# Residual additions moved from TensorE products to VectorE in a two-stack transformer kernel

## What was changed

The residual products, their constant and their places in the norms and between the gate products are gone, and the down products start their banks. VectorE adds half of each bank to `x` as the bank completes, ScalarE squares `x` after each addition.

```diff
@@ scalar, norm
-                    if i < PIECES - 1:
-                        act.wait_ge(dn_bank, (summed - 3) * (PIECES - 1) + i + 1)
-                    else:
-                        act.wait_ge(dn_done, (summed + 1) * FT)
-                    nc.scalar.activation(nsq[:, k, :], ps[:, i, :].rearrange("p (a t) -> p a t", t=T), ACT.Square,
-                                         scale=0.5).then_inc(norm_sq, 1)
+                    act.wait_ge(halved, (summed - 3) * PIECES + i + 1)
+                    nc.scalar.activation(nsq[:, k, :], x[:, k, :], ACT.Square).then_inc(norm_sq, 1)
@@ vector
-            def half_to_x(key):
+            def onto_x(call):
 
                 for b in range(PIECES):
-                    dve.wait_ge(norm_sq, PIECES * n_id[key] + b + 1)
-                    nc.vector.tensor_scalar(x[:, 2 * b:2 * b + 2, :], ps[:, b, :].rearrange("p (a t) -> p a t", t=T),
-                                            0.5, None, ALU.mult).then_inc(resid, 1)
+                    xx = x[:, 2 * b:2 * b + 2, :]
+                    if b < PIECES - 1:
+                        dve.wait_ge(dn_bank, (call - 3) * (PIECES - 1) + b + 1)
+                    else:
+                        dve.wait_ge(dn_done, (call + 1) * FT)
+                    nc.vector.scalar_tensor_tensor(xx, ps[:, b, :].rearrange("p (a t) -> p a t", t=T), 0.5, xx,
+                                                   ALU.mult, ALU.add).then_inc(halved, 1)
...
+                onto_x(3 + 2 * l)
                 rest_t(0)
-                half_to_x(("mix", l, 0))
-                dve.wait_ge(resid, PIECES * (3 * l + 1))
+                dve.wait_ge(halved, PIECES * (2 * l + 1))
                 norm_split(("mix", l, 0), x, None, per_channel("mix", l))
...
                 if l + 1 < LAYERS:
                     rest_a(5 + 2 * l, 0)
-                half_to_x(("ffn1", l + 1, 0) if l + 1 < LAYERS else ("final", 0, 0))
-                dve.wait_ge(resid, PIECES * (3 * l + 3))
+                onto_x(4 + 2 * l)
+                dve.wait_ge(halved, PIECES * (2 * l + 2))
@@ tensor
-            def norm_residual(key, call, pieces, tokens, spread, after):
-
-                norm_sums(key, lambda i: residual(call, pieces[i]))
-                residual(call, tokens)
-                norm_tokens(key)
-                residual(call, spread)
-                norm_spread(key)
-                residual(call, after)
...
-                                           start=(f == 0 and n % 2 == 0 and call < 3), stop=(f == FT - 1))
+                                           start=(f == 0 and n % 2 == 0),
+                                           stop=(f == FT - 1))
...
                 gate_up(0)
-                residual(call, last)
                 gate_up(1)
...
-                    norm_residual(("ffn1", l, 0), 3, [(), (0, 1), (2, 3), (4, 5)], (6,), (7,), ())
+                    norm(("ffn1", l, 0))
                     ffn(3, ("ffn1", l, 0))
                 else:
-                    norm_residual(("ffn1", l, 0), 5, [(), (), (), ()], (0,), (1,), (2, 3, 4))
-                    ffn(5, ("ffn1", l, 0), last=(5, 6, 7))
+                    norm(("ffn1", l, 0))
+                    ffn(5, ("ffn1", l, 0))
...
-                norm_residual(("ffn2", l, 0), 4 + 2 * l, [(), (), (), (0, 1)], (2,), (3,), (4, 5))
-                ffn(4 + 2 * l, ("ffn2", l, 0), last=(6, 7))
+                norm(("ffn2", l, 0))
+                ffn(4 + 2 * l, ("ffn2", l, 0))
```

More of the change, by code:

```diff
@@ L88 @@
 LEVELS = [2, 4, 8, 16, 32]
-C2, C2_N = spans([("ident", P), ("fold", STRIP), ("ones", P), ("eps_rms", 1), ("one", 1), ("twice", P), ("headones", P), ("headsum", QT * 8), ("headrow", QT * P),
+C2, C2_N = spans([("ident", P), ("fold", STRIP), ("ones", P), ("eps_rms", 1), ("one", 1), ("headones", P), ("headsum", QT * 8), ("headrow", QT * P),
                   ("restart", T), ("strict", CHUNK), ("incl", CHUNK), ("low1", CHUNK), ("up1", CHUNK),
@@ L150, in constants @@
     fold = np.tile(np.eye(STRIP), (STRIPS, 1))
-    c2 = dict(ident=np.eye(P), twice=2.0 * np.eye(P), fold=fold, ones=np.ones((P, P)), headones=two, headsum=headsum.reshape(P, -1),
+    c2 = dict(ident=np.eye(P), fold=fold, ones=np.ones((P, P)), headones=two, headsum=headsum.reshape(P, -1),
               headrow=headrow.reshape(P, -1),
@@ L353, in program @@
             sem(n) for n in ("gu_done", "dn_done", "sg_ready", "hid_mul", "hid_rounded", "hid_ready", "ffn_out"))
+        halved = sem("halved")
         gate_summed, up_summed = sem("gate_summed"), sem("up_summed")
@@ L1381, in rounds @@
                         round_a(4 + 2 * l, 0)
-                norm(("ffn2", l, 0), x[:, :, :], ready=3 * l + 1, between=rounds)
+                norm(("ffn2", l, 0), x[:, :, :], ready=l, between=rounds)
                 round_h(split_id[("ffn2", l, 0)])
@@ L2137, in _ @@
                         .then_inc(resid, 1)
-                dve.wait_ge(resid, PIECES * (3 * l + 2))
+                dve.wait_ge(resid, PIECES * (l + 1))
                 norm_split(("ffn2", l, 0), x, 4 + 2 * l, per_channel("ffn2", l))
@@ L2199, in ada_turn, with norm_sums @@
                 mm.then_inc(ada_turned, 1)
-            def norm_sums(key, before=None):
+            def norm_sums(key):
                 n, bank = n_id[key], norm_bank(key)
@@ L2206, in norm_sums @@
                 for k in range(KD):
-                    if before is not None and k % (KD // PIECES) == 0:
-                        before(k * PIECES // KD)
                     strip = slice(k % STRIPS * STRIP, (k % STRIPS + 1) * STRIP)
@@ L2319, in wide_gate_up, with ffn @@
                 return mm
-            def ffn(call, key, beside=None, last=()):
+            def ffn(call, key, beside=None):
                 c0, d0 = chunk0[f"ffn{call}"], call * FT
```

## What the kernel has to compute

```python
for l in range(2):
    x = x + 0.5 * ffn(rmsnorm(x, ffn1_norm[l]))     # calls 3 and 5
    x = x + mix(rmsnorm(x, mix_norm[l]))            # two linear-attention branches
    x = x + 0.5 * ffn(rmsnorm(x, ffn2_norm[l]))     # calls 4 and 6
out = rmsnorm(x, final_norm)
```

## The kernel as it stood

| | |
|---|---|
| time, median of 3 runs | 2412.64 us (2412.21 to 2414.31) |
| span of the profiled execution | 2409.9 us |
| TensorE (PE) busy | 2313.2 us, 96% |
| VectorE (DVE) busy | 1495.0 us, 62% |
| ScalarE (ACT) busy | 1056.7 us, 44% |
| mean granted TensorE clock | 0.989 |
| granted clock, 1001 to 1004 and 1004 to 1007 us (first ffn1 norm) | 0.50 and 0.52 |
| granted clock, 1007 to 1010 us | 1.00 |
| residual products | 64 records, median 379 ns |

### Its profile

One profiled execution on the slowest core, in us unless ns is written; L12 is line 12 of the kernel. 1 busy time (PEld: TensorE's weight loads), 2 busy tenths in 40 slices (PEclk: granted clock), 3 DMA queues, 4 the chain that ended last, 5 costly groups with the idle time before them and its releaser, 6 DMA issues.

```text
span 2409.9 us, 47516 instructions
## 1 busy us (share of the span) xinstructions
PE 2313.2 (96%) x19232; PEld 2062.4 (86%) x19232; DVE 1495.0 (62%) x2371; ACT 1056.7 (44%) x1653; POOL 300.0 (12%) x242
## 2 busy tenths in 40 slices
PE   7989999999999899899999999999999999999998
PEld 4757899999867799799898889899899988989997
DVE  3255466656536766676667554766766667655765
ACT  3255553544336433433355524433433455435333
POOL 0000000100000000000015427000000035345000
PEclk9999999999999999999999999999999998999999
DMA  7365544454336554355342214654454341225442
GB/s 296 123 229 210 218 165 178 182 184 175 122 142 228 212 187 183 111 200 187 135 157 89 90 71 150 226 186 186 163 183 183 114 140 71 89 73 206 186 183 104
DMA packets 65657, 392.53 MB, mean 163 GB/s; under 512 B 7280, under 2 KB 7536, under 8 KB 28144
## 3 DMA queue, kind: packets, MB, share of 16 engines
q1 hardware_dynamic: 64224, 383.81, 43.2%
q10 hardware_dynamic: 1008, 5.17, 0.6%
q0 software_dynamic: 288, 1.57, 0.2%
HBM read 389.48 MB, written 1.05 MB: 162 GB/s over the span
## 4 chain that ended last, share of the span: by engine, by line
PE 83%; DVE 7%; issue 3%; ACT 2%; POOL 2%; DMA 1%; SPq 0%; DVEq 0%; POOLq 0%; ACTq 0%
PE ps L2315 19%; PE ps L2317 10%; PE ps L2263 8%; PE ps L2264 8%; PE ps L2265 8%; PE ps L2269 4%; PE ps L2274 4%; PE ps L2270 4%; PE ps L2400 3%; PE ps L2826 3%; POOL t_lo L687 2%; PE ps L2967 1%; PE ps L2415 1%; DMA work<-in_wa 1%; DVE work L1588 1%
## 5 line engine op out<-in xcount | busy, mean ns | idle before, releaser
L2315 PE MATMUL ps<-h_parts,w_hi 128*128 128x512 f32 x2000 | 712.0, 398 | 1.6 <-DVE w_lo L1479 1.6
L2317 PE MATMUL ps<-h_parts,w_lo 128*128 128x256 f32 x2000 | 561.7, 281 | 0.0
L2315 PEld LDWEIGHTS ps<-h_parts,w_hi 128*128 128x128 f32 x2000 | 376.0, 188 | 89.4 <-DVE w_lo L1479 2.4
L2317 PEld LDWEIGHTS ps<-h_parts,w_lo 128*128 128x128 f32 x2000 | 378.0, 189 | 0.0
L1479 DVE TENSOR_TENSOR w_lo<-ring_a,w_hi 128x1024 fp32r<-128x1024 f32 x308 | 363.0, 1219 | 13.2 <-ACT w_hi L781 13.0
L2263 PE MATMUL ps<-hid_hi,d_hi 128*128 128x256 f32 x1232 | 349.0, 283 | 0.0
L2264 PE MATMUL ps<-hid_lo,d_hi 128*128 128x256 f32 x1232 | 348.8, 283 | 0.0
L2265 PE MATMUL ps<-hid_hi,d_lo 128*128 128x256 f32 x1232 | 348.6, 283 | 0.0
L814 ACT ACTIVATE sg<-sg 128x256 f32<-128x256 f32 x130 | 54.4, 418 | 649.8 <-DVE sg L1534 649.8
L781 ACT CAST w_hi<-ring_a 128x1024 fp32r<-128x1024 f32 x308 | 305.7, 1041 | 9.3 <-DMA ring_a<-in_wa 9.3
L1534 DVE TENSOR_REDUCE sg<-ps 128x256 f32<-128x512 f32 x130 | 89.8, 691 | 300.6 <-PE ps L2317 300.6
(11 more groups left out here) (391 smaller groups left out, 3853.3 us busy)
## 6 DMA issues: line engine op xcount, KB each, us to landing
ring_a<-in_wa SPq DMA_DIRECT2D x260, 1024.0 KB, 4.8
ring_d<-in_wd SPq DMA_DIRECT2D x154, 512.0 KB, 5.2
spares<-in_wa SPq DMA_DIRECT2D x14, 1024.0 KB, 6.3
ring_d<-in_wa SPq DMA_DIRECT2D x8, 1024.0 KB, 6.7
work<-in_wa SPq DMA_DIRECT2D x6, 1024.0 KB, 20.0
work<-in_small POOLq DMA_DIRECT2D x2, 768.0 KB, 4.7
work<-in_c ACTq DMA_DIRECT2D x1, 1088.0 KB, 5.1
c<-in_c ACTq DMA_DIRECT2D x1, 1045.0 KB, 7.7
```

What stands on the lines that cost most here:

```text
L2315: nc.tensor.matmul(out, w_hi[:, f % 2, part, k, :], h_parts[:, k], start=(k == 0), stop=False, skip_group_check=True)
L2317: mm = nc.tensor.matmul(out[:, 1, :], w_lo[:, f % 2, part, k, :], h_hi[:, k, :], start=False, stop=(k == KD - 1), skip_group_check=True)
```

## A guess before measuring

The prediction took TensorE (96% busy) to bound the kernel. Its terms, 2.5 + 2.8 - 1.1 - 1.0 - 2, summed to +1.2 us, so 2413.8 us, range 2410.5 to 2418.

## On the chip

Change in run time: +0.16%.

The change made the kernel slower by 0.16%: over 15 executions of each, the ratio to the kernel before is 1.0016, 95% interval 1.0009 to 1.0023 (medians 2418.94 and 2413.44 us). The medians lie 5.5 us apart. Of 2412.64 us that ratio is +3.9 us, or 2416.5 us.

The account below looks back on a forecast made before the run.

Parts of the forecast that it names:

- the likeliest case: Whole kernel: passes and longer squares outweigh what the removed residuals return, +1.2 us, 2413.8 us; chance of within 0.2% 0.82.
- Three late passes: Both mix norms and final norm: VectorE pass over the last bank plus longer square, about 0.85 us each, 2.5 in all.
- The second ffn1 norm: VectorE, busy with w_lo until 1700.35, makes its four passes only then; last square ends later, cost 2.8 us.
- Products between the gate products of call 5: Six residual records between the first two gate products lie on the path; removal returns about 1.1 of 1.46 us.
- The ffn2 norms: Both ffn2 norms: sums start later than the last squares are ready; removal returns 0.5 us each.
- The first ffn1 norm: Sums wait behind half-clock residuals and could end some 3.3 us sooner; low clock eats some, gain taken as 2 us.
- the clock's term: Low clock in early gate products, counted only behind the first ffn1 norm, where it eats some of 3.3 us.
- a rival: Without filler, clock halves through 48 first gate products (5.8 us) of two calls: about 2423 us; chance of slower 0.12.

Follow-up runs that it names:

- the repeat: The kernel after, unchanged, run again beside the kernel with filled FFN norms on one chip: ratio 1.0020 to the kernel before, median 2418.87 us.

## Afterwards

### Why the prediction was right in its direction and short in its size

The forecast was 2413.8 us, +1.2 us, with a range of 2410.5 to 2418 and "within 0.2%" as the likeliest outcome. By the ratio the change cost 3.9 us (0.16%, interval 0.09 to 0.23%), 2416.5 us; the median of all 15 executions, 2418.94 us, lies just above the range, beside 2413.44 us for the kernel before.

The main cause of the slowdown is the VectorE pass that now stands between the last down product and the last square of four norms. In the profile of the kernel after, those norms took 0.77, 2.56, 0.76 and 0.75 us longer, 4.84 us in all, and in every run that kept these additions in the same order the same lengthenings came back. Leaving out the residual products alone, with ScalarE still squaring out of PSUM (and the old `x` missing from the sum), made the kernel 4.1 us faster (ratio 0.9983, 0.9974 to 0.9992).

The second cause is TensorE's clock, which the likeliest case left out except in one place. The kernel after with throw-away products put back only into the waits of the four norms ahead of the FFN calls kept the passes (4.85 us), got 3.5 us back in the stretches around those norms, and came to a ratio of 1.0006 to the kernel before, +1.4 us; the kernel after beside it on one chip came to 1.0020, +4.8 us. So 3.4 us of the 4.8 came from those waits. The two intervals overlap (0.9997 to 1.0015, 1.0011 to 1.0029), but the traces show the step: the clock held behind these norms with the waits filled, and where it fell the stretch behind took 1.6 us longer.

Point by point:

- **Three late passes, forecast 0.85 us each.** They took 0.77, 0.76 and 0.75 us longer. The pass itself took 0.69 us, as forecast. The forecast's 0.51 us for a square from PSUM was a misreading: it is a quarter of a joined row of 2.05 us whose four records overlap. Single records took 0.59 to 0.61 us from PSUM and 0.63 us from SBUF, so the longer square is worth some 0.03 us and not 0.12. The Trainium skill ("VectorE: DVE Perf Modes", Specifications) says that VectorE sits closer to SBUF and ScalarE closer to PSUM; the trace agrees for ScalarE, with a median of 0.60 us from PSUM against 0.63 us from SBUF for a square of 128x512.
- **The second ffn1 norm, forecast 2.8 us.** It took 2.56 us, for the reason given: VectorE was still at `w_lo` when the down products ended. With the additions put ahead of `w_lo` that norm cost only 0.69 us more than before.
- **Products between the gate products of call 5, forecast -1.1 us.** Right where the clock held: -1.12 us with the products left out alone, and -1.13 with the waits filled. In the kernel after the stretch came out at +0.44, with the clock at 0.68 behind that norm.
- **The ffn2 norms, forecast -0.5 us each.** From the last addition of the residual stream to the reciprocal, the norm of layer 0 went from 3.98 us (1505.25 to 1509.23) to 3.44 us (1506.43 to 1509.87), that of layer 1 from 4.10 to 3.44. That was right; in layer 0 the half-rate gate products behind it then cost 1.6 us, three times what it gave.
- **The first ffn1 norm, forecast -2 us.** It gave -1.75 us and, in the repeat, -1.38; with the waits filled -2.43. The granted clock was 0.50 in the 5 us around its reciprocal and 0.69 in the 10 us behind, which is the loss that the forecast had set against 3.3 us.
- **The step that failed is the clock's term.** The forecast priced it at nothing for calls 4 and 5 in its likeliest case, and told it only as a rival in which it cost 5.8 us in each of two calls (twice 5.8 us on top of the forecast is 2425 us, not the 2423 that it gave). The clock did fall behind the norms of calls 4 and 5, to 0.68 over 10 us, and each fall cost 1.6 us. Ahead of call 4, about half of the 48 products of the first gate tile started 0.21 us apart in place of 0.12. Not all of that shows in the time, since with the clock held TensorE stood 0.63 us for `w_lo` ahead of the second tile, and that wait was gone. On one chip, filling the waits gave back 3.4 of 4.8 us.

What TensorE did before the clock fell: in the 5 us around the reciprocal it was busy for 4.99 us before and 3.52 us after in the first ffn2 norm, 4.92 and 3.71 us in the second ffn1 norm. Take the two ffn2 norms and the second ffn1 norm of every profile. In the four kernels with products in the waits (the kernel before, the additions with all residual products kept, all six norms filled, the FFN norms filled) the clock over the 10 us behind was 1.00 in all 12 cases. In the four profiles without them (the kernel after twice, the products left out, the additions ahead of `w_lo`) it was 0.66 to 0.83 in 10 cases and 1.00 in two. The Trainium skill ("TensorE: Matmul & The Clock Gate", Part 1) says that the array's clock is set by how busy TensorE has been of late; the trace agrees in that direction, with products 0.21 us apart at first and 0.12 us apart from about 1517.2 us on, in the first gate tile of call 4 of the kernel after.

The busy time in a norm does not settle it alone. Behind the second ffn2 norm of the kernel after the clock held with TensorE busy for 3.45 of the 5 us, and with the products left out it fell to 0.66 behind the first ffn2 norm with the same 3.45 us. The kernel before shows the same in its mix norms, which never had such products: 3.84 us in both, and 1.00 behind one, 0.83 behind the other. What decides between such cases is not shown.

What stays open: the stretches that were compared lose 0.6 us in the one profile of the kernel with the products left out, so where its 4.1 us came from is not shown. The mix stages, which the change does not touch but for their norm, differed by -4.2 to +1.3 us from profile to profile. In the three profiles with VectorE's additions and empty waits the first was 0.6 to 0.7 us longer than before and the second 1.6 to 1.7 us shorter; the first was 4.2 us shorter with all six norms filled but 1.3 us longer with the FFN norms alone filled. The reason is not known. The part ahead of the first ffn1 norm was 1.0 to 3.4 us longer in every other profile than in that of the kernel before (987.0 us), so whole spans of two profiles are no measure of the change. Whether holding the clock in the mix norms is worth anything was not settled: the ratios with and without it, 0.9997 and 1.0006, come from two chips and have intervals that overlap.

### What to carry to other kernels

Before taking "useless" or off-path products away from TensorE, look at what the clock does behind the waits that they fill: 40 small records whose results were overwritten, put into the waits of four norms, gave back 3.4 us. When a result moves from "read straight out of PSUM" to "added first by another engine", the added pass stands in the chain at its full length for the last piece, and at far more where that engine is still busy with earlier work (0.77 against 2.56 us here), so put it ahead of work that nobody waits for yet (0.69 us). The two edits, the additions ahead of `w_lo` and throw-away products in the waits, were run one at a time, not together.

### What was not expected of the hardware

The clock fell in a norm in which TensorE had no single wait longer than 1.10 us (0.45, 0.47, 0.55 and 1.10 us in the first ffn2 norm after), and took until about 1517.2 us, five microseconds into nearly unbroken gate products, to come back. And it is not the same in every execution: the same kernel on the same chip ran from 2413.84 to 2420.67 us, with mean clocks from 0.983 to 0.976, so one profile of such a kernel shows one draw. In the two profiles of the kernel after, the stretch behind the second ffn2 norm was +0.10 us in one (clock 1.00, TensorE busy for 3.45 of the 5 us around the reciprocal) and +1.61 us in the other (0.71, 3.52 us).
